# Expert routing by groups of two heads, and modulation vectors computed in pieces inside attention

## The chip, the cores and the metric

The kernel runs on one core of a Trainium2 chip. The metric is the device time of one execution in microseconds (us). PE is TensorE, ACT ScalarE, DVE VectorE, POOL GpSimd; SP is SyncE, whose queue issues most DMAs.

## What is computed

One inference step of a hybrid backbone with two layers, over 128 context tokens and 512 latent tokens of width D = 1024 (five tiles of 128 tokens). The reference, cut to what matters:

```python
for l in range(DEPTH):
    mod_ctx = split(silu(c_ctx) @ w_mod[l] + b_mod[l], 6)
    mod_lat = split(silu(c)     @ w_mod[l] + b_mod[l], 6)
    # trunk_layer, for the context tokens and for the latent tokens
    sh1, sc1, g1, sh2, sc2, g2 = mod
    h = x * (1 + sc1) + sh1
    y = token_mixing(h)       # h @ w_in, four mixers, merge gates, output projection
    x = layer_norm(alpha * x + g1 * y)
    h = x * (1 + sc2) + sh2
    y = peer(h)
    x = layer_norm(alpha * x + g2 * y)

def peer(xb):                 # per block of 128 tokens, 8 heads
    s = einsum(xb @ wq, keys)                 # (token, head, 2, 128)
    sv, si = top_k(s, 16)
    cand = sv[:, :, 0, :, None] + sv[:, :, 1, None, :]
    best, pos = top_k(cand, 16)               # 16 picks a head, 128 a token
    e, g = expert_ids(si, pos), softmax(best)
    act = gelu(einsum(u_tab[e], xb))
    return einsum(g * act, v_tab[e])
```

The modulation is one vector times a matrix of 1024 x 6144 per token group and layer. A token reads 128 rows of `u_tab` and 128 rows of `v_tab` (4 KB each), per layer.

## The kernel before

`build` runs `start_stage` once and then, for each layer: `mod_stage`, `project_stage` (w_in), `attention_stage`, `gdn_prepare`, `rwkv_prepare`, the scans, `rwkv_stage`, `merge_stage`, `project_stage` (peer_wq) and `expert_stage`. Each is a `Stage`: all engines meet at a barrier at its end, so stages follow one another.

`start_stage` copies the inputs into the scratch tensor X and writes three rows of zeros. `mod_stage` takes w_mod in 12 chunks of 512 columns (2 MB each) with two buffers, multiplies each on PE with the two conditioning vectors as weights (128x2), adds the bias on DVE, and stores all six vectors in MOD, one row per tile.

`MergeColumns` (`mc`) computes the 4096 columns of the merge gates as 80 units: 16 column chunks of 256, by five tiles. A unit is eight matrix products on PE into one PSUM bank (`multiply`), then a copy by ACT (`read_out`). SP loads a chunk of weights (1 MB, two buffers) and stores a finished chunk. The units are put between the work of other stages: 40 into attention (one per head and tile), 25 into `gdn_prepare` (five a tile), 15 into `rwkv_prepare` (three a tile). As there is one bank, a unit waits for the copy of the one before it.

In `attention_stage` the order on PE is: scores of unit u+1, then for unit u the transposes, the column unit, the product with the values. ACT does exponent, copies, and last the column copy. The SBUF tile `shift` holds a table of 4 MB by which the bias is built before the first unit.

`gdn_prepare` and `rwkv_prepare` work a tile at a time: DVE and POOL do elementwise work, ACT the nonlinear functions and the column copies in a fixed order, PE the columns (and in `rwkv_prepare` three transposes and four small products a tile).

`expert_stage`: a written order, `expert_turns`, is walked by all engines. POOL gathers rows by indirect DMA (one pick of 128 tokens, 512 KB) into 16 slots used in turn; a gather waits until the slot's former row has been used, and the first gather of a tile waits for that tile's indices (`s.idx`). A pick has a "dot" (DVE: u row times h) and, LAG = 67 picks later, a "sum" (ACT makes a diagonal of the weight, PE adds the v row into PSUM). "route" (L700 to L752) is DVE's routing of a tile, cut in 33 portions: 16 sorted halves (`top16` of 128 scores), the sums `cand`, 8 times `top16` of 256, then positions, two one-hot searches (`hot`), indices, softmax. The routing of tile 0 stands alone at the head; that of tile i+1 has one portion after every third dot of tile i. "scores" (PE and ACT) are made a tile at a time: four blocks of transposes, then four of products. At the head PE, ACT and DVE wait for all constants (`s.const`, the last being `beta`).

## Time and profile before

| | us |
|---|---|
| median of 3 runs (lowest, highest) | 9198.04 (9194.07, 9204.49) |
| the profiled execution | 9197.24 |
| its span in the trace | 9195.4 |
| PE busy | 6883.3 (75%) |
| DVE busy | 5144.9 (56%) |
| POOL busy | 3559.9 (39%) |
| ACT busy | 1684.4 (18%) |

The page's second part cuts the span in 40 equal slices. Each layer has a stretch of some eight slices in which the DMA rate stands near 410 GB/s; that is the expert stage. The stages before it are read one by one in time windows and timelines, since each has another engine that is late. "PEclk" is TensorE's granted clock as a share of 2.4 GHz.

### The profile page before, as it was taken

How to read it: one execution, taken by the hardware profiler on the slowest of the kernel's cores; microseconds unless marked ns; L12 is line 12 of the kernel's file. 1: busy time of each engine (PE TensorE's matmuls, PEld its weight loads, DVE VectorE, ACT ScalarE, POOL GpSimd, SP SyncE). 2: the span in 40 equal slices, each digit the busy share in tenths (PEclk: the TensorE clock that was granted, in tenths of full speed). 3: DMA queues.
4: the chain of work that ended last, by engine and by line, in shares of the span. 5: the costliest groups of instructions: out<-in, count | busy, mean ns of one | idle time of the engine just before them, and what ended most of it. 6: DMA issues, size and time to landing. Idle time of an engine off the chain costs nothing. (4 is left out here: it accounts for less than half of the span.)

```text
span 9195.4 us, 80768 instructions
## 1 busy us (share of the span) xinstructions
PE 6883.3 (75%) x29482; PEld 4471.9 (49%) x29482; DVE 5144.9 (56%) x7797; ACT 1684.4 (18%) x3290; POOL 3559.9 (39%) x2894
## 2 busy tenths in 40 slices
PE   6989558788771777777769895587888717777776
PEld 2878448778341223222238783487883513222222
DVE  3532657553557676675435326565535476766754
ACT  0013134311110111111100132243112101111111
POOL 1320512100213777777614205111002137777776
PEclk8989779988885999999989897798878859999999
DMA  4331531121425999999943224311214269999999
GB/s 177 119 107 57 182 137 44 50 58 33 184 82 209 383 409 400 402 409 409 374 168 129 96 64 176 137 47 47 60 56 167 75 228 385 410 406 401 410 409 360
DMA packets 705833, 1943.91 MB, mean 211 GB/s; under 512 B 135157, under 2 KB 210550, under 8 KB 700922
## 3 DMA queue, kind: packets, MB, share of 16 engines
q0 software_dynamic: 368640, 1342.34, 37.0%
q1 hardware_dynamic: 336810, 596.59, 18.4%
q8 instruction: 226, 3.70, 0.2%
q14 instruction: 157, 1.28, 0.0%
HBM read 1798.87 MB, written 146.12 MB: 212 GB/s over the span
## 5 line engine op out<-in xcount | busy, mean ns | idle before, releaser
L659 PE MATMUL expert_acc<-expert_row,expert_diag 128*128 128x512 f32 x4864 | 2377.9, 618 | 962.5 <-DMA expert_row<-in_peer_v,expert_idx 624.0
L780 DVE CUSTOM_DVE_ANT_0 expert_junk<-expert_row,expert_h 128x1024 f32<-128x1024 f32 x1280 | 1552.6, 1221 | 1052.5 <-DMA expert_row<-in_peer_u,expert_idx 1030.2
L659 PEld LDWEIGHTS expert_acc<-expert_row,expert_diag 128*128 128x128 f32 x4864 | 852.1, 192 | 2482.9 <-issue 1178.3
L626 POOL DMA_INDIRECT expert_row<-in_peer_u,expert_idx x1280 | 1229.8, 961 | 716.9 <-issue 336.1
L626 POOL DMA_INDIRECT expert_row<-in_peer_v,expert_idx x1280 | 1241.4, 970 | 471.5 <-issue 293.5
L361 POOL TENSOR_TENSOR proj_wl<-proj_w,proj_wh 128x2048 fp32r<-128x2048 f32 (+1 forms) x80 | 444.8, 5560 | 1192.8 <-DVE proj_wh L405 1192.8
L693 ACT ACTIVATE expert_diag<-expert_ident,expert_wt 128x128 f32<-128x128 f32 x1216 | 472.2, 399 | 2179.6 <-PE expert_acc L659 2099.5
L1146 PE MATMUL mcols_ps<-mcols_w,hidden_hT 128*128 128x256 f32 x2560 | 614.3, 395 | 129.4 <-ACT mcols_o L1155 111.1
L336 PE MATMUL proj_ps<-proj_wl,proj_hT 128*128 128x512 f32 (+1 forms) x1600 | 634.6, 397 | 54.9 <-issue 49.0
L336 PE MATMUL proj_ps<-proj_wh,proj_hT 128*128 128x512 f32 (+1 forms) x1600 | 630.9, 394 | 0.0
L336 PE MATMUL proj_ps<-proj_wh,proj_hTl 128*128 128x512 f32 (+1 forms) x1600 | 630.3, 394 | 0.0
L1146 PEld LDWEIGHTS mcols_ps<-mcols_w,hidden_hT 128*128 128x128 f32 x2560 | 497.1, 199 | 233.0 <-ACT mcols_o L1155 126.9
L1987 POOL TENSOR_TENSOR scan_kl<-scan_hkT,scan_ex 128x1024 f32<-128x1024 f32 x70 | 180.6, 2580 | 943.2 <-ACT scan_ex L1952 943.2
L336 PEld LDWEIGHTS proj_ps<-proj_wl,proj_hT 128*128 128x128 f32 x1600 | 305.3, 191 | 127.4 <-issue 50.6
L405 DVE SCALAR_TENSOR_TENSOR proj_wh<-proj_w,proj_dist 128x2048 fp32r<-128x2048 f32 (+1 forms) x80 | 348.4, 4355 | 2.7
L336 PEld LDWEIGHTS proj_ps<-proj_wh,proj_hT 128*128 128x128 f32 x1600 | 305.7, 191 | 67.4
L336 PEld LDWEIGHTS proj_ps<-proj_wh,proj_hTl 128*128 128x128 f32 x1600 | 304.9, 191 | 68.6
L1472 POOL TENSOR_TENSOR gprep_xs<-gprep_xs,gprep_cw 128x1536 f32<-128x1536 f32 x10 | 39.1, 3906 | 738.2 <-DMA gprep_rope<-in_rope 731.8
L940 PE MATMUL merge_ps<-merge_wb,merge_yT 128*128 128x512 f32 x640 | 299.5, 630 | 29.3 <-ACT merge_yT L1016 25.5
L401 DVE SCALAR_TENSOR_TENSOR proj_dist<-proj_w 128x2048 f32<-128x2048 f32 (+1 forms) x80 | 193.7, 2421 | 170.6 <-PE proj_ps L336 138.8
L2675 POOL TENSOR_TENSOR rw_kd<-rw_x,rw_dec 128x1024 f32<-128x1024 f32 x10 | 23.5, 2349 | 664.3 <-ACT rw_emid L2626 664.3
L349 ACT COPY proj_o<-proj_ps 128x512 f32<-128x512 f32 (+1 forms) x120 | 69.4, 584 | 1011.4 <-PE proj_ps L336 1011.4
(456 smaller groups left out, 10086.3 us busy)
## 6 DMA issues: line engine op xcount, KB each, us to landing
proj_w<-in_w_in SPq DMA_DIRECT2D x30, 2048.0 KB, 9.8
mod_w<-in_w_mod SPq DMA_DIRECT2D x24, 2048.0 KB, 7.8
mcols_w<-in_w_in SPq DMA_DIRECT2D x32, 1024.0 KB, 6.5
scratch_PR<-proj_o SPq DMA_DIRECT2D x30, 1024.0 KB, 5.3
rprep_xs<-scratch_PR SPq DMA_DIRECT2D x30, 928.0 KB, 12.4
gprep_xs<-scratch_PR SPq DMA_DIRECT2D x30, 768.0 KB, 8.8
scratch_RQ<-rprep_res SPq DMA_DIRECT2D x10, 2304.0 KB, 7.0
rw_x<-scratch_RQ SPq DMA_DIRECT2D x40, 512.0 KB, 7.2
```

What stands on the lines that cost most here:

```text
L336: mm = pe.matmul(ps[:, m, 0:width], ours[:, k, m * P:(m + 1) * P], theirs[:, b, k, 0:width], start=(k == 0 and n_product == 0), stop=(k == ...
L349: copy(o[:, b, m, 0:width], ps[:, m, 0:width]).then_inc(s, 1)
L361: pool.tensor_tensor(w_low[:, b, blocks, cols], w[:, b, blocks, cols], w_high[:, b, blocks, cols], ALU.subtract).then_inc(s_low, 1)
L401: dve.scalar_tensor_tensor(out=dist[:, :, cols], in0=w[:, b, blocks, cols], scalar=4097.0, in1=w[:, b, blocks, cols], op0=ALU.mult, op1=AL ...
L405: dve.scalar_tensor_tensor(out=w_high[:, b, blocks, cols], in0=w[:, b, blocks, cols], scalar=4097.0, in1=dist[:, :, cols], op0=ALU.mult, o ...
L626: pool.indirect_dma_start(out=slot(kind, n), out_offset=None, in_=e.peer_u if kind == "dot" else e.peer_v, in_offset=bass.IndirectOffsetOn ...
L659: mm = pe.matmul(acc[:, i % 2, c, :], diag[:, done % DIAGS, :], slot("sum", n)[:, c * CHUNK:(c + 1) * CHUNK], start=(k == 0), stop=(k == P ...
L693: act.activation(diag[:, done % DIAGS, :], ident[:], ACT.Copy, scale=wt[:, k:k + 1])\
L780: dve.tensor_tensor_reduce(junk[:, n % 2], slot("dot", n), flat(h[:]), 1.0, 0.0, ALU.mult, ALU.add, hid[:, k:k + 1]).then_inc(s.dot, 1)
L940: mm = pe.matmul(ps[:, (n_mm + half) % 4, :], lhs(c), rhs(c, cols), start=(c == 0), stop=(c == depth - 1))
L1146: mm = pe.matmul(self.ps[:, 0:self.W], self.hT[:, k, m * P:(m + 1) * P], self.w[:, c % 2, k, :], start=(k == 0), stop=(k == KD - 1))
L1987: pool.tensor_tensor(kl[:, v % 2], hkT[:], ex[:, v % 2], ALU.mult).then_inc(h.kl, 1)
```

## The change

There are four edits.

1. `mod_stage` goes. `start_stage` computes only the first two vectors (shift and scale of the first norm) of layer 0: four chunks of 512 columns, each with a buffer and bank of its own. It stores the activated conditioning vectors in the scratch tensor CS. The copies into X are issued behind the weight loads. MOD has two rows.
2. `LateModulation` computes the other four vectors of the layer and the first two of the next in 24 pieces of 256 columns, in attention: PE multiplies, DVE adds the bias (and 1 for scale vectors), SP loads weights (1 MB, ring of four, in the memory of `shift`) and biases and stores each piece.
3. In attention only 15 of the 40 units still carry a merge column unit, 24 carry a modulation piece, one carries nothing. `gdn_prepare` gets 35 units instead of 25, `rwkv_prepare` 30 instead of 15. Both get a second PSUM bank for the units, so a unit waits for the copy of the one before the last. Eight units stand ahead of the first tile in `gdn_prepare`, seven in `rwkv_prepare`; there, two of the five units of a tile stand before the small products.
4. Routing goes by groups of two heads (32 picks), 20 groups a layer, each in 11 portions. The head routes only group 0; its loads are split so that the first group's part comes first. LAG is 35. A group's scores are one block of transposes and one of products. POOL waits for the indices of each group.

The core of the diff:

```diff
@@ start_stage @@
+                for j in range(n_chunks):
+                    sp.dma_start(w[:, j], e.w_mod_first[:, j * CHUNK:(j + 1) * CHUNK]
+                                 .rearrange("(k p) n -> p k n", p=P)).then_inc(s_w[j], 16)
+                copy = Loads(sp, s_copy)
+                copy(e.X[0:CTX, :], e.x_prompt)
+                copy(e.X[CTX:, :], e.x_sample)
...
+                out(e.CS, c_in[:])
                 sp.wait_ge(s_scaled, 1)
+                out(e.MOD[:, 0:FIRST], mod[:])
...
+class LateModulation:
+    W = 256
+    COUNT = 6 * D // W
+    RING = 4
...
+    def load_w(self, sp, f):
+        b = f % self.RING
+        if f >= self.RING:
+            sp.wait_ge(self.s_mm, f - self.RING + 1)
+        sp.dma_start(self.w[:, b], self.e.w_mod_late[self.l][:, f * self.W:(f + 1) * self.W]
+                     .rearrange("(k p) n -> p k n", p=P)).then_inc(self.s_w[b], 16)
...
+    def multiply(self, pe, f):
+        b = f % self.RING
+        if f == 0:
+            pe.wait_ge(self.s_c, 16)
+        pe.wait_ge(self.s_w[b], 16 * (f // self.RING + 1))
+        if f:
+            pe.wait_ge(self.s_kept, f)
+        for k in range(KD):
+            mm = pe.matmul(self.ps, self.c[:, k, :], self.w[:, b, k, :], start=(k == 0), stop=(k == KD - 1))
+        mm.then_inc(self.s_mm, 1)
...
@@ expert_turns @@
-HALF_PICKS = PICKS // 2
-LAG = HALF_PICKS + 3
-PORTIONS = 33
+GROUP_HEADS = 2
+GROUP = GROUP_HEADS * TOPK
+LAG = GROUP + 3
+PORTIONS = 11
+AHEAD = GROUP // 2
...
+    if n < AHEAD:
+        return PORTIONS + -(-PORTIONS * (n + 1) // AHEAD)
+    return min(PORTIONS * GROUPS, 2 * PORTIONS + PORTIONS * (n + 1 - AHEAD) // GROUP)
...
     yield "scores", 0
+    yield "scores", 1
+    for p in range(PORTIONS):
+        yield "route", (0, p)
     yield "hidden", 0
     yield "shifted", 0
...
+        if n % GROUP == AHEAD - 6 and g + 2 < GROUPS:
+            yield "scores", g + 2
+        if i < TILES:
+            while routed < routed_after(n):
+                yield "route", (routed // PORTIONS, routed % PORTIONS)
+                routed += 1
...
@@ expert_stage @@
+                sp.dma_start(flat(q[:, 0:BLOCK]), rows(e.QH, 0)[:, 0:BLOCK * P]).then_inc(s.q0, 16)
+                sp.dma_start(ident[:], e.ident).then_inc(s.ident, 16)
+                sp.dma_start(keys[:, 0:BLOCK], e.keys_t[l][:, 0:BLOCK]).then_inc(s.keys0, 16)
...
-                    if kind == "dot" and n % PICKS == 0:
-                        pool.wait_ge(s.idx, tile_of(n) + 1)
+                    if kind == "dot" and n % GROUP == 0:
+                        pool.wait_ge(s.idx, n // GROUP + 1)
...
@@ MergeColumns and the stages that carry it @@
-        if f:
-            pe.wait_ge(self.s_kept, f)
+        before = f if other is None else f - 1
+        if before > 0:
+            pe.wait_ge(self.s_kept, before)
...
-NA_FILL, GDN_FILL, RWKV_FILL = 8 * TILES, 5 * TILES, 3 * TILES
+NA_FILL, GDN_FILL, RWKV_FILL = 3 * TILES, 7 * TILES, 6 * TILES
+COLUMN_UNITS = [u for u in range(NA_H * TILES) if u % 13 < TILES and u < 39]
+MOD_UNITS = [u for u in range(NA_H * TILES) if u not in COLUMN_UNITS][:LateModulation.COUNT]
...
@@ attention_stage @@
+                sp.wait_ge(s_bias, NT)
+                for f in range(late.RING):
+                    late.load_w(sp, f)
+                    late.load_bias(sp, f)
...
@@ gdn_prepare @@
+        n_first, n_each = 8, (8, 6, 6, 5, 2)
...
@@ rwkv_prepare @@
+        FIRST, EARLY, LATE = 7, 2, 3
...
                     pe.transpose(pt[0:64, 2 * P:3 * P], xs[:, 1, o0 + P:o0 + 192], ident[:]).then_inc(s.t, 1)
+                    for f in range(begin(m), late):
+                        mc.multiply(pe, f, other)
                     pe.wait_ge(s.tc, 2 * m + 2)
...
@@ build @@
-            mod_stage(nc, e, l)
```

## Rows read from the trace of the kernel before

**Rows 1.** Windows: start:end us, busy us (x count) by engine, clock, DMA share, GB/s.

```profile
624.70:932.80 308.10, 277.91 (x1460) 236.13 (x1460) 75.92 (x169) 94.62 (x228) 0.00 (x0) 0.92 0.25 76
932.80:1092.70 159.90, 100.40 (x400) 79.30 (x400) 107.35 (x71) 32.35 (x50) 87.19 (x30) 0.85 0.48 169
1092.70:1279.60 186.90, 91.80 (x295) 59.55 (x295) 116.23 (x110) 49.00 (x94) 48.41 (x10) 0.68 0.46 178
2785.30:2880.60 95.30, 24.36 (x96) 20.07 (x96) 66.19 (x211) 10.49 (x18) 0.04 (x1) 0.50 0.26 95
3090.00:4400.00 1310.00, 1000.59 (x2142) 368.87 (x2140) 843.20 (x1724) 218.48 (x545) 971.60 (x1008) 0.98 1.02 406
```

**Rows 2.** Windows of 30 us inside the first layer's expert stage.

```profile
2970.00:3000.00 30.00, 0.00 (x0) 0.00 (x0) 29.28 (x66) 0.00 (x0) 16.27 (x16) 0.50 0.85 283
3450.00:3480.00 30.00, 24.70 (x76) 14.91 (x75) 12.29 (x20) 7.94 (x18) 13.25 (x15) 0.72 0.88 335
3810.00:3840.00 30.00, 27.42 (x63) 11.36 (x62) 16.03 (x30) 5.74 (x17) 22.98 (x24) 1.00 1.01 394
```

**Rows 3.** Timeline of the expert stage's head: start us, us, engine, line, operation.

```profile
2803.35 1.11 PE L641 MATMUL expert_pt<-expert_ident,expert_q 128*128 128x128 f32 x4 [24.28 <-DMA expert_beta<-in_ln_b]
...
2812.26 0.30 DVE L705 MAX8 expert_sv<-expert_sc 128x8 f32<-128x128 f32 x1 [6.44 <-ACT expert_sc L678]
...
2841.73 2.29 DVE L717 TENSOR_TENSOR expert_cand<-expert_sv 128x2048 f32<-128x2048 f32 x1
...
2865.72 2.29 DVE L737 TENSOR_TENSOR expert_hot<-expert_partf,expert_iota 128x2048 f32<-128x2048 f32 x1
...
2880.56 1.11 POOL L626 DMA_INDIRECT expert_row<-in_peer_u,expert_idx  x1 [139.14 <-DVE expert_idx L747]
```

**Rows 4.** Timeline of SP's DMA queue at the modulation stages.

```profile
22.53 85.56 SPq L168 DMA_DIRECT2D mod_w<-in_w_mod  x12
...
131.13 0.37 SPq L109 DMA_DIRECT2D proj_ident<-in_ident  x1
...
4603.98 0.35 SPq L109 DMA_DIRECT2D mod_c_in<-in_c_cols  x1
...
4717.02 0.37 SPq L109 DMA_DIRECT2D proj_ident<-in_ident  x1
```

**Rows 5.** Timeline of PE, first and last pair of modulation chunks.

```profile
30.68 15.89 PE L193 MATMUL mod_ps<-mod_w,mod_c_in 128*2 128x512 f32 x32 [30.68 <-DMA mod_w<-in_w_mod]
...
108.46 13.89 PE L193 MATMUL mod_ps<-mod_w,mod_c_in 128*2 128x512 f32 x32 [0.91 <-DMA mod_w<-in_w_mod]
```

**Rows 6.** Timeline of PE in attention, a latent and a context unit.

```profile
746.99 3.62 PE L1146 MATMUL mcols_ps<-mcols_w,hidden_hT 128*128 128x256 f32 x16
...
896.65 0.33 PE L1273 MATMUL na_pt<-na_ident,na_s 128*128 128x128 f32 x1 [0.27 <-ACT na_s L1322]
```

**Rows 7.** Timeline of ACT in gdn_prepare: prologue's end, last column copy.

```profile
957.98 0.24 ACT L1496 ACTIVATE gprep_gates<-gprep_ab 128x40 f32<-128x40 f32 x1
...
1084.11 0.37 ACT L1155 COPY mcols_o<-mcols_ps 128x256 f32<-128x256 f32 x1 [3.81 <-PE mcols_ps L1146]
```

**Rows 8.** Timeline of rwkv_prepare: SP after tile 0, PE after a pause.

```profile
1167.39 2.67 SPq L2178 DMA_DIRECT2D rprep_xs<-scratch_PR  x3
...
1217.84 2.08 PE L2274 MATMUL rprep_ps<-rprep_w,rprep_loraT 64*128 64x512 f32 x4 [7.01 <-ACT rprep_res L2249]
...
1223.38 4.91 PE L1146 MATMUL mcols_ps<-mcols_w,hidden_hT 128*128 128x256 f32 x16
```

**Rows 9.** DMA issues at the expert stage's head: KB each, median us to landing.

```profile
expert_q<-scratch_QH SPq DMA_DIRECT2D x2, 1024.0 KB, 4.9
```

**Rows 10.** Timeline of DVE and POOL during routing, expert stage.

```profile
3715.67 2.29 DVE L737 TENSOR_TENSOR expert_hot<-expert_partf,expert_iota 128x2048 f32<-128x2048 f32 x1
...
3716.38 2.39 POOL L626 DMA_INDIRECT expert_row<-in_peer_v,expert_idx  x1 [0.30 <-issue]
...
3719.07 0.94 POOL L626 DMA_INDIRECT expert_row<-in_peer_u,expert_idx  x1 [0.31 <-issue]
```

More of the change, by code:

```diff
@@ L210, in _ @@
                     dve.wait_ge(s_mm, j + 1)
-                    dve.tensor_tensor(mod[:, cols], ps[0:2, j % 2, :], bias[:, cols], ALU.add).then_inc(s_add, 1)
+                    dve.tensor_tensor(mod[:, cols], ps[0:2, j, :], bias[:, cols], ALU.add).then_inc(s_add, 1)
                 dve.wait_ge(s_add, n_chunks)
-                for part in (1, 4):
-                    ins = dve.tensor_scalar(mod[:, part * D:(part + 1) * D], mod[:, part * D:(part + 1) * D],
-                                            1.0, None, ALU.add)
-                    if part == 1:
-                        step(ins)
@@ L538, in expert_stage @@
         s = named(**{n: st.sem(n) for n in
-                     "const x q mod gate out t qT mm sc best exp idx g h dot cub tanh wt diag sum add read var std new "
+                     "ident q0 keys0 keys const affine x q mod gate out t qT mm sc best exp idx g h dot cub tanh wt diag sum add read var std new "
                      "dve".split()})
@@ L709, in top16, with route @@
                     step(dve.max_index(i16[:, 8:16], v16[:, 8:16], rest))
-                def route(i):
-                    for b in range(HP):
-                        dve.wait_ge(s.sc, 4 * i + b // 4 + 1)
-                        top16(sc[:, b, :], left[:], sv[:, b, :], si[:, b, :])
+                def route(g):
+                    tile, here = g // IN_TILE, of_group(g)
+                    dve.wait_ge(s.sc, g + 1)
+                    for b in range(BLOCK):
+                        top16(sc[:, g % 2, b, :], left[:], sv[:, b, :], si[:, b, :])
                         yield
@@ L1137, in store, with bank, multiply @@
           .then_inc(self.s_out[c % 2], 16)
-    def multiply(self, pe, f):
+    def bank(self, f, other):
+        return (self.ps if other is None or f % 2 == 0 else other)[:, 0:self.W]
+    def multiply(self, pe, f, other=None):
         c, m = f // TILES, f % TILES
@@ L1154, in read_out @@
             act.wait_ge(self.s_out[c % 2], 32 * (c // 2))
-        act.copy(self.o[:, c % 2, m, :], self.ps[:, 0:self.W]).then_inc(self.s_kept, 1)
+        act.copy(self.o[:, c % 2, m, :], self.bank(f, other)).then_inc(self.s_kept, 1)
     def stored(self, sp):
@@ L1444, in _ @@
                 load(2)
+                c = NA_FILL // TILES
+                for _ in range(EARLY_COLUMNS):
+                    mc.store(sp, c)
+                    mc.load(sp, c + 2)
+                    c += 1
                 for m in range(TILES):
@@ L1449, in _ @@
                         load(m + 3)
-                    c = NA_FILL // TILES + m
-                    mc.store(sp, c)
-                    mc.load(sp, c + 2)
+                    if c < (NA_FILL + GDN_FILL) // TILES:
+                        mc.store(sp, c)
+                        mc.load(sp, c + 2)
+                        c += 1
                 sp.wait_ge(s.q, 2)
@@ L1496, in _ @@
                 act.activation(gates[:, :, 8:16], ab[:, :, 8:16], ACT.Sigmoid).then_inc(s.q, 1)
+                for f in range(n_first):
+                    mc.read_out(act, NA_FILL + f, other)
                 for m in range(TILES):
+                    done = NA_FILL + n_first + sum(n_each[:m])
                     act.wait_ge(s.conv, m + 1)
@@ L2193, in _ @@
                 load(2)
+                c_first = (NA_FILL + GDN_FILL) // TILES
+                mc.store(sp, c_first)
+                mc.load(sp, c_first + 2)
                 for m in range(TILES):
@@ L2260, in _ @@
             def _(pe):
+                for f in range(NA_FILL + GDN_FILL, begin(0)):
+                    mc.multiply(pe, f, other)
                 pe.wait_ge(s.weights, 16 * 10)
                 for m in range(TILES):
+                    late = begin(m) + (EARLY if m else 0)
                     xs = xs3[:, m % 3]
@@ L2276, in _ @@
                     pe.matmul(ps[:, 3, :], loraT[:, 1, :], g2[:], start=True, stop=True).then_inc(s.mm, 1)
-                    for f in range(RWKV_FILL // TILES):
-                        mc.multiply(pe, NA_FILL + GDN_FILL + RWKV_FILL // TILES * m + f)
+                    for f in range(late, begin(m + 1)):
+                        mc.multiply(pe, f, other)
             @block.vector
```

382 lines of the change are left out of this document (212 added, 170 removed).

## The prediction

> **What bounds the kernel now.** No engine bounds the whole span: the stages follow one another behind barriers, so I read the page's 40 slices first, then one window per stage, then the timeline of the engine that is late in it. In the stage windows the reader should see three sorts of stage [rows 1]. In attention PE is busy 278 of 308 us: PE is the bound. In the two preparations nobody is (PE 100 of 160 and 92 of 187 us, DVE 107 and 116): there a chain runs through DVE, ACT and PE in their fixed orders. In the expert stage's steady part the DMA share is 1.02 and 406 GB/s flow: the gathers are the bound, and 1280 of them (671 MB) need about 1640 us a layer however they are ordered. Ahead of them lie 95.3 us with DMA nearly idle. Inside, two losses show [rows 2]: early windows in which DVE is full (29.3 of 30 us) while only 283 GB/s flow, and windows where the second kind of work on PE (more, smaller instructions) stands with 335 to 394 GB/s. The head's timeline [rows 3] tells what the 95 us are: the first transposes wait for `beta`, the last of twelve loads, until 2803.35; DVE routes a whole tile from 2812.26 on; the first gather starts at 2880.56. Last, SP's queue shows each modulation stage as a stretch in which nothing else runs [rows 4].
>
> The sum below is made against the profiled execution, 9197.2 us (span 9195.4), which is 0.8 us under the median of the three runs; so it serves for the median as it is.
>
> **Modulation of layer 1: -113 us.** The stage runs from 4603.98 to 4717.02 [rows 4] and is removed whole; the barrier before it stays as that before the projection. Its products reappear in attention (below).
>
> **Start and modulation of layer 0: -84 us.** The projection began at 131.13. Now four chunks are left. From the first weight DMA's issue to the first product it took 22.53 to 30.68, 8.2 us [rows 4, 5]; issued at about 2.5 us, behind three small loads, that gives 10.7. The first pair of chunks takes 15.9 us and a warm pair 13.9 [rows 5], so the products end at 40.5. From the last product's end (108.46 + 13.89 = 122.35) to the next stage it was 8.8 us; two stores instead of six and one scaling fewer make that about 6.3. The stage ends near 47. The X copies (2.6 MB) stand behind 8.4 MB of weights: 11 MB at 406 GB/s is 27 us, done before. Bounds: 78 (a slow first chunk) to 88.
>
> **Attention: -5 us a layer.** 24 pieces replace column units. A record of 512 columns took 13.89/32 = 0.43 us with two-column weights [rows 5], so a 256-column one 0.22; a column unit's 16 records took 3.62 us, 0.23 each [rows 6]. The price on PE is the same, and in the 32 latent units PE has no gap, so nothing changes there; that ACT no longer copies is worth nothing. In the context units PE waits 0.27 us for the exponent, which ACT makes behind the column copy [rows 6]: that goes in seven units (2 us), and the last unit carries nothing (3.5 us). DVE gains an addition of a 2x256 piece per unit, ahead of its wait for the exponent; queued behind it are the reciprocal and the row scaling, and PE's next values wait for those. DVE is busy 76 of 308 us, so they have 2 us and more to spare. SP gains three issues a unit. Weights come at 1 MB per unit of about 6.5 us, 160 GB/s, three units ahead. If that cover is gone each piece waits some us: bounds -8 to +10.
>
> **gdn_prepare: -4 us a layer.** 35 units at 3.46 us (746.99 to 750.45, [rows 6]) are 121 us of PE in a stage of 160. ACT cannot copy before its prologue ends at 958.2 [rows 7]; two units are done by then (two banks), 33 more at 3.5 us give 1075. Before, the last copy was at 1084.11 [rows 7], and it set the end. But ACT must copy eight units before the first sigmoid, which comes 13 us later than before; that delay stays for three tiles (DVE and POOL have slack of their own there) and shrinks to about 5 us at the end, because the last tile carries two units. DVE then ends near 1081, and the stage 4 us earlier. SP's third early column store stands ahead of the first tile's store; I find it served just before. Bounds -8 to +10.
>
> **rwkv_prepare: -10 us a layer.** Fifteen more units, 52 us of PE. Seven run before the first tile is loaded: free. Of the five per tile two stand where PE waited 7.0 us for ACT [rows 8]: two units are 6.9 us, free. They also remove the pause after which PE ran slowly: the four small products took 5.5 us and the first unit 4.91 us instead of 3.6 at full clock [rows 8, 6]; the stage's mean granted clock is 0.68 [rows 1]. With the second bank three units take 10.4 instead of about 13 us. A tile's turn, before 7.0 + 5.5 + 13 and some 1.5 us of ACT, 27 us, so falls to about 23, where DVE (116/5 = 23 us a tile [rows 1]) becomes the next limit. Against it: column chunk 13 is now loaded behind tile 3's rows, issued at 1167.39 after tile 0 is done [rows 8], and is needed near 1178; I give 6 to 8 us back. Four turns of 4 us less 7 make 10. Bounds -18 to +8.
>
> **Expert head: -67 us a layer.** The first group needs 256 KB of q and keys. The 1 MB load of q landed 4.9 us after issue [rows 9]; I take 2789.5 for q0, ident and keys0. From the first transposes to the first MAX8 it was 8.9 us with four blocks of transposes ahead of the first products [rows 3]; with one it is 4.5, so 2794. Routing a tile took 68.3 us (2812.26 to 2880.56): 29.5 for sixteen halves, 2.3 for `cand`, 21.7 for eight heads and small steps, 14.8 for the one-hot search and indices. All but the fixed part of some 40 instructions shrinks to a quarter: 17.1 + 2.4 = 19.5 us. The first gather starts at 2813.5. Bounds: 60 to 70.
>
> **After the head: 0.** DVE bounds the start in both. Before, 283 GB/s are 1.85 us a gather [rows 2], of which a third of a portion is 0.6, so a dot is about 1.2. Before, 67 dots go by before a sum, some 121 us until 84 gathers are out (107 us of DMA): 14 us plus landing lost. Now the first 16 dots carry 19.6 us of routing, the next 20 carry 0.6 each: 79 us until 52 gathers are out (67 of DMA), about 12 us plus landing. Equal within the bounds of -8 and +10.
>
> **Score blocks: -10 us a layer.** A tile's scores hold PE for some 17 us (an estimate: 8.9 us to the first block of scores [rows 3], three more of 2 to 3 us), about what 16 slots cover, and PE is behind already: three windows of the first layer's stage lie at 335 to 394 GB/s [rows 2], together 10 us under 406. A quarter of it holds PE 4.5 us, which slots cover.
>
> **Steady part: 0.** Group routing takes 4 x 19.6 = 78 us of DVE per tile instead of 68, and the waits for exponent, tanh and indices come four times as often. Between two groups' indices lie 82 us of gathers; DVE has 38 us of dots, 20 of routing and some 7 of the rest. The indices of a group are due nine dots (23 us) before POOL needs them. The nearest cover is thin on POOL: 1008 gathers, 971.6 us busy [rows 1] and a gap of 0.30 after each, fill 1274 of 1310 us.
> A gather that meets a one-hot tensor_tensor of 2.29 us takes 2.39 instead of 0.94 us [rows 10]; pieces of 0.6 us meet fewer gathers and hold each for less, so grouping frees POOL a little. The Trainium skill (SBUF — State Buffer, "Who interferes with whom") says the contrary on both counts: copies, casts and tensor_scalar in two-port modes keep GpSimd from writing descriptors, tensor_tensor doesn't (the page marks that as inferred). Row and rule differ on tensor_tensor, and the row decides for it; on the short casts no row here decides, and that is rival 1.
>
> **The sum.** 113 + 84 + 2 x (5 + 4 + 10 + 67 + 10) = 389; 9197 - 389 = 8808 us, 4.2% less.
>
> **The rivals.**
> 1. POOL becomes the bound of the steady part. Fifteen further sets of some ten short DVE instructions a layer, each of 0.25 us, would hold POOL up to 38 us, against 36 of slack; with the lumps it costs 20 us a layer: 8848. For it: the thin slack. Against: short instructions rarely meet a gather's start. Chance 0.12.
> 2. The preparations stretch, since ACT's order, not PE's time, sets them: half of the displaced units' 86 us shows, 43 a layer, and the gains of 14 are gone: 8808 + 28 + 86 = 8922. For it: the sigmoid behind eight copies. Against: PE's own total fits with 40 us to spare. Chance 0.08.
> 3. The head's gain is given back: DVE, full in the early windows, makes the start so slow that gathers reach full rate as late as before: 8808 + 134 = 8942. Against: the count above. Chance 0.05.
> 4. Slower than before: the gathers drain at each group, because POOL's in-order wait for indices comes before DVE has made them, DVE itself waiting for ACT's exponent behind ACT's diagonals. A full drain is 16 slots of 1.29 us and a landing such as the 4.9 us [rows 9], 25.5 us, at 38 boundaries: 970 us, 9778. It decides from 10.2 us a boundary (389/38). Against: 23 us of lead. Chance 0.03.
>
> **How the numbers follow.** The forecast, 8808, has 0.72. The range takes in rival 1, a bound of the preparations either way (up to 25 us) and of the expert stage (up to 30): 8755 to 8885. It leaves out rivals 2 to 4 and the ends. About 0.2%, 18 us, is what a measurement can tell from no change. Faster by more: 0.96; within it: 0.01; slower by more: 0.03.
>
> **What would show it.** The projection's first DMA near 47 us; no gap between the first layer's last X store and the second's projection beyond 6.5 us; attention near 303 us with PE without gaps; preparations near 156 and 177 us; 28 us from the expert stage's first DMA to the first gather; no window under 400 GB/s after the start. Wrong it would be by gathers of 1 us and more on average (rival 1), ACT idle before column copies with DVE idle before the sigmoid (rival 2), a long wait of POOL for `expert_idx` after the first (rival 4).

## The result, and the profile after

The changed kernel takes 8828.6 us (median of four runs, 8815.9 to 8833.0) against 9199.5 us for the kernel before in the same measurement: a ratio of 0.9600 with a 95% interval of 0.9586 to 0.9614, 4.0% faster. The forecast was 8808, its range 8755 to 8885. The profiled execution took 8815.9 us, its span is 8813.8.

Windows of the changed kernel (columns as in [rows 1]): attention, the two preparations, the expert stage up to its first gather, and from there to its end.

```profile
541.68:843.09 301.41, 280.15 (x1444) 191.12 (x1444) 87.19 (x200) 87.20 (x202) 0.00 (x0) 0.92 0.42 133
843.09:999.52 156.43, 125.56 (x560) 109.02 (x560) 109.31 (x71) 35.79 (x60) 87.33 (x30) 0.92 0.56 195
999.52:1184.55 185.03, 133.53 (x535) 104.15 (x535) 121.97 (x110) 54.21 (x108) 48.79 (x10) 0.85 0.56 208
2675.98:2703.75 27.77, 9.29 (x36) 7.53 (x36) 17.90 (x65) 4.92 (x8) 0.00 (x1) 0.50 0.58 211
2703.75:4422.63 1718.88, 1249.87 (x2700) 466.72 (x2700) 1203.83 (x2734) 268.99 (x711) 1219.46 (x1280) 0.96 1.00 397
```

Against [rows 1]: attention has about the same PE time in 6 us less; gdn_prepare has 25 us more of PE in 3.5 us less; rwkv_prepare 42 us more of PE in hardly less time (185.0 for 186.9), which is the one large miss; the head has shrunk from 95.3 to 27.8 us.

SP's queue at the start, and across the first layer's end:

```profile
1.86 9.87 SPq L148 DMA_DIRECT2D start_w<-in_w_mod_first  x4
...
41.01 0.22 SPq L109 DMA_DIRECT2D scratch_MOD<-start_mod  x1
...
43.81 0.37 SPq L109 DMA_DIRECT2D proj_ident<-in_ident  x1
...
4414.76 0.32 SPq L659 DMA_DIRECT2D scratch_X<-expert_t  x1
4422.63 0.35 SPq L109 DMA_DIRECT2D proj_ident<-in_ident  x1
```

The projection starts at 43.81 instead of 131.13, and between the layers no modulation stage is left [rows 4]. The expert stage's head, as PE's, DVE's and POOL's timelines show it:

```profile
2679.75 1.12 PE L702 MATMUL expert_pt<-expert_ident,expert_q 128*128 128x128 f32 x4 [9.99 <-DMA expert_ident<-in_ident]
2684.34 0.29 DVE L766 MAX8 expert_sv<-expert_sc 128x8 f32<-128x128 f32 x1 [19.43 <-ACT expert_sc L739]
2703.75 1.10 POOL L685 DMA_INDIRECT expert_row<-in_peer_u,expert_idx  x1 [71.39 <-DVE expert_idx L809]
```

The first transposes start 3.8 us after the stage's first DMA (18.1 before, [rows 3]), the top-16 search at 8.4, and routing the first group takes 19.4 us.

A stage's length below is the time from its first DMA to that of the next stage (for the last expert stage, to the issue of the last copy of the output); where two numbers stand, they are layer 0 and layer 1.

```
term                         forecast    measured
modulation, layer 1          -113        -113.0
start and modulation         -84         -87.3
attention, a layer           -5          -5.6 / -4.2
gdn_prepare                  -4          -3.5 / -3.5
rwkv_prepare                 -10         -1.9 / -1.6
expert head                  -67         -67.5 / -67.8
expert, from first gather    -10         -4.5 / -7.3
all other stages, both       0           -13.9
sum                          -389        -381.6 (span)
```

The -13.9 lies in stages that no edit but a load's row touches. The executions below show these stages differing by as much with the same code.

### The profile page after: what moved, and what is told of

The parts are those of the page before. It is cut to its first block and busy times, and to the rows that moved or that the text cites. A ratio compares the mean times of both kernels' runs of the same rounds, so it can differ in the third digit from the quotient of the medians.

```text
span 8813.8 us, 83153 instructions
## 1 busy us (share of the span) xinstructions
PE 6911.6 (78%) x30058; PEld 4513.9 (51%) x30058; DVE 5228.3 (59%) x8462; ACT 1683.1 (19%) x3369; POOL 3526.7 (40%) x2894
## 3 DMA queue, kind: packets, MB, share of 16 engines
q1 hardware_dynamic: 367154, 604.87, 19.5%
## 5 line engine op out<-in xcount | busy, mean ns | idle before, releaser
L722 PE MATMUL expert_acc<-expert_row,expert_diag 128*128 128x512 f32 x4992 | 2441.5, 620 | 887.5 <-DMA expert_row<-in_peer_v,expert_idx 570.2
L722 PEld LDWEIGHTS expert_acc<-expert_row,expert_diag 128*128 128x128 f32 x4992 | 880.7, 193 | 2425.5 <-issue 1349.0
L841 DVE CUSTOM_DVE_ANT_0 expert_junk<-expert_row,expert_h 128x1024 f32<-128x1024 f32 x1280 | 1554.2, 1221 | 904.9 <-DMA expert_row<-in_peer_u,expert_idx 848.8
L685 POOL DMA_INDIRECT expert_row<-in_peer_v,expert_idx x1280 | 1221.3, 954 | 502.3 <-issue 285.3
L1213 PE MATMUL mcols_ps<-mcols_w,hidden_hT 128*128 128x256 f32 x1504 | 351.7, 388 | 32.0 <-PEq L85 23.2
L1213 PEld LDWEIGHTS mcols_ps<-mcols_w,hidden_hT 128*128 128x128 f32 x1504 | 291.3, 196 | 75.3 <-issue 25.9
L1003 PE MATMUL merge_ps<-merge_wb,merge_yT 128*128 128x512 f32 x640 | 297.9, 627 | 27.1 <-ACT merge_yT L1079 25.5
L395 DVE COPY proj_o<-proj_ps 128x512 f32<-128x512 f32 (+1 forms) x80 | 53.8, 676 | 358.3 <-PE proj_ps L382 358.3
```

Source lines behind the costliest of these rows:

```text
L395: copy(o[:, b, m, 0:width], ps[:, m, 0:width]).then_inc(s, 1)
L685: pool.indirect_dma_start(out=slot(kind, n), out_offset=None, in_=e.peer_u if kind == "dot" else e.peer_v, in_offset=bass.IndirectOffsetOn ...
L722: mm = pe.matmul(acc[:, i % 2, c, :], diag[:, done % DIAGS, :], slot("sum", n)[:, c * CHUNK:(c + 1) * CHUNK], start=(k == 0), stop=(k == P ...
L841: dve.tensor_tensor_reduce(junk[:, n % 2], slot("dot", n), flat(h[:]), 1.0, 0.0, ALU.mult, ALU.add, hid[:, k:k + 1]).then_inc(s.dot, 1)
L1003: mm = pe.matmul(ps[:, (n_mm + half) % 4, :], lhs(c), rhs(c, cols), start=(c == 0), stop=(c == depth - 1))
L1213: mm = pe.matmul(self.bank(f, other), self.hT[:, k, m * P:(m + 1) * P], self.w[:, c % 2, k, :], start=(k == 0), stop=(k == KD - 1))
```

## The experiments

**The expert stage alone.** The kernel before, with the new `expert_turns` and `expert_stage` put in and nothing else.

> The kernel before with the new expert stage alone (routing in groups of two heads, its shorter head, its loads); modulation stages, attention and preparations are those of before. Theory: the parts are additive, so this gives what the two expert stages gave between the two profiles (72.0 and 75.1 us) and nothing else: about 147 us less than before, 9052 us, with 27.5 to 28 us from the stage's first DMA to the first gather. The terms put down for it before the result were 67 + 10 a layer, 154 us, 9045. Rival: part of the expert stage's gain comes from the other edits (MOD stored by two rows, less modulation traffic), or is given back where the next stage is an unchanged modulation stage: a gain under 130 us.

Measured: 9040.0 us (9038.4 to 9057.9) against 9177.9 for the kernel before on the same chip, 138 us less; the ratio is 0.9854 (0.9834 to 0.9874), which is 116 to 152 us. The 147 of the theory lie inside, but so do gains under the rival's 130; the stage lengths decide. Its expert stages last 1747.9 and 1745.0 us (1746.7 and 1743.0 in the changed kernel, 1818.7 and 1818.1 before), 71 and 73 us less, and the first gather comes 27.6 and 27.3 us after the first DMA. So the routing's gain is its own and needs none of the other edits. This kernel also has the preparations of before, at 156.2, 158.7 and 186.9, 188.2 us, and the merge of before, at 315.6 and 314.5 us, where the profile of before had 320.9 twice: the drop of merge that I had not forecast is scatter between executions, and so is that of the scan (535.4 before, 528.6 here with the same code). Over twelve executions of kernels with the new preparations the scan read 527 to 534 us, `rw` 474 to 485, the merge 315 to 319. All projections, scans, `rw` and merges together take 3995.8 us in the profile of before, 3982.1 in that of the changed kernel, 3982.6 here and 3980 to 3998 in the twelve: the -13.9 is scatter.

**rwkv_prepare: the column chunks ahead of the wait.** The changed kernel shows this on PE and in SP's queue:

```profile
1094.47 6.08 PE L1213 MATMUL rprep_other<-mcols_w,hidden_hT 128*128 128x256 f32 x16 [8.98 <-DMA mcols_w<-in_w_in]
...
1122.97 5.49 PE L1213 MATMUL mcols_ps<-mcols_w,hidden_hT 128*128 128x256 f32 x16 [4.23 <-DMA mcols_w<-in_w_in]
```

```profile
1072.69 0.33 SPq L2313 DMA_DIRECT2D scratch_RQ<-rprep_res  x1
1073.07 2.68 SPq L2289 DMA_DIRECT2D rprep_xs<-scratch_PR  x3
1075.79 1.26 SPq L1198 DMA_DIRECT2D scratch_PR<-mcols_o  x1
1077.10 1.29 SPq L1199 DMA_DIRECT2D scratch_PR<-mcols_o  x1
1078.57 0.79 SPq L1191 DMA_DIRECT2D mcols_w<-in_w_in  x1
```

SP comes to the load of chunk 13 only after tile 0 is done, behind a 2.3 MB store and three loads of 0.9 MB; PE waits for it until 1094.47, and likewise for chunk 14. The edit:

```diff
                 for m in range(TILES):
+                    c = c_first + m + 1
+                    mc.store(sp, c)
+                    if (c + 2) * TILES < mc.COUNT:
+                        mc.load(sp, c + 2)
                     sp.wait_ge(s.done, m + 1)
 ...
-                    c = c_first + m + 1
-                    mc.store(sp, c)
-                    if (c + 2) * TILES < mc.COUNT:
-                        mc.load(sp, c + 2)
```

> The changed kernel with one edit in rwkv_prepare: SP stores a column chunk and loads the next one before it waits for the tile, not after it. Theory: the two waits of PE for column weights in each of these stages (8.98 us at 1085.5 and 4.23 us at 1118.7 in layer 0) are why the stage lost only 1.9 us of the 10 forecast; without them the stage falls from 185.0 to about 173 us (12, bounds 9 to 13) in each layer, the kernel by 24 us to about 8805. Rival: the chain of DVE and ACT through the tiles sets the end and PE's waits only fill its slack: the waits go, the stage stays within 4 us of 185, the kernel within 8 us.

Measured: 8804.4 us (8798.1 to 8819.7). The ratio to the kernel before, 0.9596 (0.9577 to 0.9615), does not tell it from the changed kernel's 0.9600; the stage lengths do, and so do root_later and ahead_24 below, taken beside it with the old order in this stage, at 8823.9 and 8819.5. The two waits are gone and the stage lasts 177.4 and 178.1 us: 7.6 and 7.1 less, neither the 12 of the theory nor the under 4 of the rival. Of the 13.2 us of waits a good half was on the path. What holds it now stands in DVE's timeline (first fence) and POOL's (second) of this kernel:

```profile
1113.85 0.69 DVE L2436 SCALAR_TENSOR_TENSOR rprep_a<-rprep_a,rprep_vec 128x512 f32<-128x512 f32 x1
1114.58 4.48 DVE L2438 SCALAR_TENSOR_TENSOR rprep_res<-rprep_a,rprep_xs 128x512 f32<-128x512 f32 x1
1119.09 4.48 DVE L2440 TENSOR_TENSOR rprep_t<-rprep_xs,rprep_res 128x512 f32<-128x512 f32 x1
```

```profile
1114.21 4.29 POOL L2332 TENSOR_TENSOR rprep_xs<-rprep_xs 128x1856 f32<-128x1856 f32 x1 [20.30 <-DMA rprep_xs<-scratch_PR]
1118.58 4.43 POOL L2333 TENSOR_TENSOR rprep_xs<-rprep_xs,rprep_mu 128x1856 f32<-128x1856 f32 x1
```

The same kind of instruction takes 0.69 us when POOL is idle and 4.48 when it starts beside one of POOL's: it ends 0.56 us after POOL's, as if it ran only then. The Trainium skill (SBUF — State Buffer, "Who interferes with whom") says that a tensor_tensor with both inputs in SBUF contends with GpSimd's reads and that the loser blocks fully; by that rule the trace agrees, 4.48 for 0.69 us.

**The difference on DVE.** chunk_first, and for tiles 3 and 4 DVE does POOL's two instructions:

```diff
-                for m in range(TILES):
+                for m in range(3):
                     ...
                     step(pool.tensor_tensor(xs[:, 2, :], xs[:, 2, :], xs[:, 1, :], ALU.subtract))
 ...
-                    dve.wait_ge(s.next, m + 1)
+                    if m < 3:
+                        dve.wait_ge(s.next, m + 1)
+                    else:
+                        step(dve.tensor_tensor(xs[:, 2, :], xs[:, 2, :], xs[:, 1, :], ALU.subtract))
+                        step(dve.tensor_tensor(xs[:, 2, :], xs[:, 2, :], mu[:, 1, :], ALU.mult))
```

> chunk_first with one more edit in rwkv_prepare: the two 128x1856 instructions that form the next row's difference are done by DVE instead of POOL for tiles 3 and 4. In chunk_first DVE instructions of 0.69 us took 2.56, 4.47, 4.48 and 4.48 us while POOL's tensor_tensor of 4.1 to 4.4 us ran, 13.2 us lost; DVE doing the work itself takes 4 x 2.09 = 8.4 us. Theory: DVE is the bound of the stage now, so it falls by 4 to 5 us from 177.4 and 178.1, the kernel by 8 to 10 us from chunk_first. Rival: DVE has slack there and POOL's work was free; the stage is then as long as before or up to 8 us longer.

Measured: 8789.6 us (8782.4 to 8792.6), stages of 170.1 and 170.4 us. That is 7.3 and 7.7 less than chunk_first, more than the 4 to 5 expected; DVE's turn per tile fell from 25.7 and 27.7 to 24.3 us twice (transposes to transposes), 4.8 us, and the rest came behind the last transposes, where PE's units follow a shorter pause. So DVE's time is what bounds these two turns: it has more work of its own, POOL holds it no longer, and the time falls. Behind the last transposes another bound stands: DVE waits 8.38 us for ACT there (10.60 in chunk_first).

**The changed kernel again,** beside the last three kernels of this section.

> The changed kernel itself, once more, beside the three kernels below: 8815 to 8830 us. It also shows how far stages that no edit touches differ from one execution to another (the scan read 528 to 536 us, the merge 314 to 321 in the executions so far), which is what the drops of merge_stage (3.5 and 3.0 us, not forecast) have to be read against.

Measured: 8819.9 us (8805.0 to 8829.4), ratio to before 0.9598 (0.9585 to 0.9612). gdn_prepare 153.9 and 153.5, rwkv_prepare 184.6 and 185.2, merge 317.5 and 318.7, expert 1746.3 and 1742.8. Against it next_on_dve is 30 us (0.34%) faster, and the two stages account for 29.3 of them. In four profiled executions with one and the same expert stage (the changed kernel twice, chunk_first, next_on_dve) it lasted 1746.3 to 1748.3 us in layer 0 and 1742.8 to 1744.5 in layer 1, so a difference of up to 2 us of this stage shows nothing.

**The price of a byte among the gathers.** The steady stretch runs at 409 GB/s. DMA issues by SP between the first and the last gather of layer 0, first of the kernel before, then of the changed one (columns: count, KB each, us to landing):

```profile
expert_q<-scratch_QH SPq DMA_DIRECT2D x2, 1024.0 KB, 8.0
```

```profile
expert_q<-scratch_QH SPq DMA_DIRECT2D x4, 1024.0 KB
...
expert_shift<-scratch_MOD SPq DMA_DIRECT2D x1, 512.0 KB, 7.1
expert_scale<-scratch_MOD SPq DMA_DIRECT2D x1, 512.0 KB, 9.4
```

Since the gathers start earlier, 3 MB of loads that used to fall into the head now stand among them. The experiment adds more of the kind:

```diff
+                    if i + 1 < TILES:
+                        for j in range(4):
+                            if i or j >= 2:
+                                sp.wait_ge(s_spare[j % 2], 16 * ((4 * i + j) // 2))
+                            sp.dma_start(spare[:, j % 2], e.keys_t[l][:, 0:HP // 2]).then_inc(s_spare[j % 2], 16)
```

> The changed kernel with 16 further loads of 512 KB (8.39 MB a layer, half of the keys into a spare buffer, four behind the store of each of the tiles 0 to 3, inside the stretch of the gathers). Theory: in that stretch the DMA engines are the bound at 409.5 GB/s, so every byte moved into it costs its own time: 8.39 MB are 20.5 us a layer, 41 us in all, 8866 to 8872 us; the same price explains why the changed kernel, which loads 3 MB more between its first and last gather (q of tile 1 and 2 in 1 MB loads, shift and scale), gave back 7.7 us a layer there. Rival: the gathers leave gaps that such loads fill; then under 10 us in all.

Measured: 8869.0 us; expert stages of 1769.2 and 1764.9, 22.9 and 22.1 us over changed_again for 8.39 MB, 2.7 us a MB. There are no gaps that hide a transfer. At the full rate of 409.5 GB/s the changed kernel's 3 MB (3.15 million bytes) are 7.7 us a layer, at the measured price 8.4; this is worked out from the price, no run takes the 3 MB away.

**Later routing, and rival 4 at its own place.** `AHEAD` is where in a group of 32 dots the next one's routing ends; the changed kernel has 16.

```diff
-AHEAD = GROUP // 2
+AHEAD = 24
```

> The changed kernel with the routing of a group ending 8 dots later (AHEAD 24 for 16; its score block moves along). The indices then come one dot (2.6 us) before POOL needs them instead of nine. Theory: nine dots of lead are more than needed; no drain, POOL's waits for the indices stay under a few us each and the 16 transfers under way cover them, and the start gains, since the first dots carry less routing: the DMA time lost in the first 200 us falls from 14.5 to about 11 us a layer, so the kernel is 0 to 8 us faster. Rival 4 of the forecast: with its lead gone POOL stops at each of the 38 group boundaries and the gathers drain, from some us up to 25.5 us a boundary: 100 us and more slower.

> The changed kernel with the routing of a group ending 14 dots later (AHEAD 30 for 16): its indices come about five dots after POOL asks for them. Rival 4 of the forecast at its own place: POOL then waits at each of the 38 boundaries. Theory: POOL's wait is 5 dots of 2.58 us, 13 us, in which the 16 transfers under way (20.6 us of DMA time) drain but don't run out, so the loss is what the queue cannot refill: POOL writes a gather in 1.24 us and the engines need 1.28, so it never catches up and each boundary costs what it lost, 0 to 5 us; 0 to 190 us in all, I take 60: 8880 us. If the drain is whole, as the rival has it (25.5 us a boundary), 970 us. If nothing drains, 8815 to 8825.

Measured: 8819.5 us (8803.1 to 8826.5) with 24, the expert stages 1745.6 and 1741.9, 0.7 and 0.9 less than in changed_again, which is within the scatter; 8844.6 us with 30, the stages 1752.2 and 1747.9, 5.9 and 5.1 more. POOL's waits in the changed kernel (first fence) and with 30 (second), both layers together:

```profile
  DVE expert_idx L809: 142.6, 2
...
DMA to landing us min/median/max: 4.2/16.5/24.6
```

```profile
  DVE expert_idx L809: 326.0, 40
...
DMA to landing us min/median/max: 4.3/7.8/14.9
```

142.6 us are the two waits of the heads. With 24 there are two more, of 12.2 us each, at the first boundary of either layer. With 30, POOL waits 183.4 us more at 38 boundaries, 4.8 us each, and the stages together grow by 11 us, 0.3 a boundary. The gather in the median lands 7.8 us after its issue instead of 16.5: the queue gives up what it had piled up. Part of the small price is this queue: from the first gather's issue to the last it is 10.8 and 11.1 us more than in changed_again, and 4.9 and 6.2 us of this come back behind the last gather. Nine dots of lead are not needed, one is enough. Rival 4's full drain (25.5 us a boundary) does not come where POOL waits for the indices at every boundary; but the wait was 4.8 us, not the 13 of my expectation, so a wait as long as the queue's 20.6 us was not tried. My 60 us for this kernel were too much as well.

**What holds POOL while it writes a gather.** Behind every second dot one extra instruction on DVE; nothing reads its output.

```diff
+                        if n % 2 and n >= PICKS:
+                            if extras:
+                                dve.wait_ge(s_extra, extras)
+                            dve.tensor_copy(moved[:], still[:]).then_inc(s_extra, 1)
+                            extras += 1
```

extra_adds has `dve.tensor_tensor(moved[:], still[:], still[:], ALU.add)` in its place.

> The changed kernel with one extra VectorE copy of 128x768 f32 from SBUF to SBUF behind every second dot from tile 1 on (256 a layer, about 0.6 us each); nothing reads the copy. With extra_adds it separates what keeps GpSimd from writing a gather's descriptors. By this case's row (a gather of 2.39 us across a tensor_tensor of 2.29 us) any VectorE instruction may do it; by the Trainium skill (SBUF - State Buffer, Who interferes with whom) a copy does and a tensor_tensor does not. Expected of both views here: about a third of the gathers that meet a copy are stretched by up to 0.6 us, the gathers' mean rises from 0.95 to about 1.0 us, and the time by 0 to 20 us a layer (rival 1's price), since POOL had 2 us of slack in 30.

> The same with an extra tensor_tensor addition of 128x512 f32, both operands in SBUF (0.69 us each), in place of the copy. If the row rules, gathers are stretched as with the copies (mean near 1.0 us) and the time rises as there; if the page rules, the gathers keep their 0.95 us and the time rises only by what VectorE loses, under 5 us a layer. VectorE goes from 22 to about 26 of 30 us busy in both.

Measured: 8825.6 us and 8838.9 us; expert stages 1748.7, 1744.8 with copies and 1749.7, 1746.1 with additions, 2 and 3 us over changed_again, of which the copies' 2 are hardly beyond the scatter. DVE and POOL of extra_adds, then of extra_copies:

```profile
3310.25 0.69 DVE L849 TENSOR_TENSOR expert_moved<-expert_still 128x512 f32<-128x512 f32 x1
...
3310.39 1.36 POOL L686 DMA_INDIRECT expert_row<-in_peer_u,expert_idx  x1 [0.31 <-DVE expert_hid L844]
3312.05 0.94 POOL L686 DMA_INDIRECT expert_row<-in_peer_v,expert_idx  x1 [0.30 <-issue]
```

```profile
3301.45 0.56 DVE L849 COPY expert_moved<-expert_still 128x768 f32<-128x768 f32 x1
...
3301.60 1.21 POOL L686 DMA_INDIRECT expert_row<-in_peer_u,expert_idx  x1 [0.31 <-DVE expert_hid L844]
```

A gather that starts inside either is longer by what was left of it less some 0.13 us: here 0.42 us longer with 0.55 left, and 0.27 with 0.41 left. Sorted by what DVE ran at their start, over both layers: 276 gathers inside an addition have a mean of 1.10 us, 312 inside a copy 1.05, 1162 inside a dot (one operand in SBUF, one in PSUM) 0.94, those inside MAX8, FIND_INDEX8, a reduce or a short cast (128x64) 0.94, those with DVE idle 0.94. So both hold it, and the row of the forecast [rows 10] was right. The inference of the Trainium skill (SBUF — State Buffer, "Who interferes with whom") that a tensor_tensor does not hold the writing of descriptors, which I had weighed there, gives no hold for the additions; the trace has one, and the measurement decides. A gather also reads its indices (`expert_idx`) from SBUF, and no run separates whether that reading or the writing is held. And it is cheap: a layer's 256 more instructions cost some 3 us at most, where rival 1 had 20 us for 150 shorter ones.

**Dips at the tile ends.** Behind the start the changed kernel still has windows under 400 GB/s, first a window with one of them, then POOL and PE in another (after tile 1, L841 is the dot, L722 the sum):

```profile
3783.00:3813.00 30.00, 22.59 (x52) 9.54 (x53) 26.33 (x50) 5.74 (x14) 20.02 (x21) 0.89 0.97 378
```

```profile
3460.77 0.93 POOL L685 DMA_INDIRECT expert_row<-in_peer_u,expert_idx  x1 [2.54 <-DVE expert_hid L841]
3463.94 1.96 POOL L685 DMA_INDIRECT expert_row<-in_peer_v,expert_idx  x1 [2.24 <-PE expert_acc L722]
```

```profile
3459.88 7.79 PE L722 MATMUL expert_acc<-expert_row,expert_diag 128*128 128x512 f32 x12 [4.21 <-ACT expert_diag L754]
```

PE waits for diagonals, which stand on ACT behind the square root, which waits for DVE. Two kernels test two causes: root_later puts the root behind three more diagonals; split_lump also cuts DVE's mean and norm in two.

```diff
-        if k == LAG + 6 and i:
-            yield "norm", i - 1
+        if k == LAG + 7 and i:
+            yield "std", i - 1
+        if k == LAG + 9 and i:
+            yield "norm", i - 1
 ...
-                    elif kind == "mean":
+                    elif kind == "std":
                         act.wait_ge(s.var, n + 1)
```

split_lump has the root at `LAG + 7` as well, the norm's last instruction one dot behind the rest, and the mean's statistics one dot behind its sum:

```diff
+        if k == LAG + 5 and i:
+            yield "mean2", i - 1
 ...
+                    elif kind == "mean2":
                         for c in range(2):
                             step(dve.bn_stats(stats[:, c, :], t[:, c * CHUNK:(c + 1) * CHUNK]))
```

> The changed kernel; in the expert stage ACT's square root for a tile's norm stands behind three more diagonals of the next tile's sums (and the norm two dots later), nothing else. Theory: the dips of the DMA rate at the tile ends (386, 378, 386 GB/s in the 30-us windows at 3453, 3783, 4113) come from ACT, which waits for DVE's variance ahead of the diagonals: PE stood 4.21 us, POOL 2.54 and 2.24 us at 3458 to 3464. Without it these dips go, from 10 to 12 us of lost DMA time behind the start of a layer about 6 go, and the kernel is 8 to 12 us faster (8817 to 8821). Rival: DVE's own lump (mean and norm, 7.5 us of DVE between two dots) is the cause; then the dips stay and the time is within 3 us of the changed kernel's.

> The changed kernel with the tile's mean and norm in the expert stage cut in two pieces each, a dot or more apart, and ACT's square root between them. The run root_later took PE's wait of 4.21 us away and the dips stayed, POOL now waiting 3.92 us for DVE's dot. Theory left over: DVE's lump of mean plus a portion of routing (5.8 us between two dots) makes POOL wait for a slot. With pieces of at most 3.1 us the dips at the tile ends go: DMA time lost behind the start falls from 11.8 and 10.7 us to about 6 a layer, the kernel is 8 to 12 us faster than the changed kernel. Rival: it is DVE's total in these stretches (25 to 26 of 30 us), not its order; then the same time within 3 us.

Measured: 8823.9 us (8820.0 to 8825.7) and 8826.3 us (8823.5 to 8836.0): nothing gained. In root_later PE no longer waits there, but POOL waits for DVE's dot instead:

```profile
3470.06 0.93 POOL L688 DMA_INDIRECT expert_row<-in_peer_u,expert_idx  x1 [3.92 <-DVE expert_hid L844]
```

In windows of 10 us I count as lost what the rate is short of 409.5 GB/s. Behind the first 200 us that is 11.8 and 10.7 us in the changed kernel and 10.3 and 9.8 in changed_again, 9.9 and 9.6 in root_later, 10.4 and 10.5 in split_lump. Both theories fall. DVE's total in these windows, 25 to 26 of 30 us, was what was left of the ideas I had. By itself it does not make a dip: extra_copies has such a window at the full rate, and the window after it stands at 409 as well.

```profile
3693.00:3723.00 30.00, 24.92 (x54) 9.78 (x55) 26.36 (x59) 4.88 (x15) 22.68 (x25) 0.94 1.03 409
```

With DVE fuller throughout, the loss behind the start is larger all the same, 14.5 and 13.3 us with copies, 13.0 and 15.3 with additions. And not every dip lies at a tile's end. The lowest window of layer 0 in the changed kernel follows a group's score block, with DVE at 21.8 us; its window, then PE and POOL:

```profile
4053.00:4083.00 30.00, 24.05 (x60) 9.84 (x60) 21.82 (x52) 6.36 (x16) 20.80 (x22) 1.00 0.98 374
```

```profile
4055.29 0.60 PE L702 MATMUL expert_pt<-expert_ident,expert_q 128*128 128x128 f32 x4
...
4058.69 7.13 PE L722 MATMUL expert_acc<-expert_row,expert_diag 128*128 128x512 f32 x16 [0.97 <-ACT expert_diag L754]
```

```profile
4060.95 1.43 POOL L685 DMA_INDIRECT expert_row<-in_peer_v,expert_idx  x1 [3.00 <-PE expert_acc L722]
```

The block keeps PE from its sums for 3.3 us, and POOL waits 3.0 us for a slot. Of the 11.8 and 10.7 us about 3.6 and 2.2 are lost behind score blocks with no tile end near; most of the rest lies at the tile ends, and what makes it stays open.

**All four edits.** chunk_first, next_on_dve, split_lump and `AHEAD` 20.

> chunk_first, next_on_dve, split_lump and AHEAD 20 in one kernel. If the parts add up: 15 to 24 for the chunks, 8 to 10 for the difference on DVE, 8 to 12 for the split, 2 for the routing's later end: 8780 to 8795 us, 30 to 45 us under the changed kernel on the same chip.

Measured: 8787.8 us (8786.1 to 8802.9), ratio to before 0.9569 (0.9556 to 0.9582), 32 us under changed_again. Its preparations carry this (170.7 twice); the expert stages give 1.7 and 2.0 us, no more than the scatter. Between it and next_on_dve no difference can be told, so next_on_dve, the smaller edit, is the better version: 8789.6 us.

## Why the prediction was right, and where it was not

- **The total.** By the medians the kernel gained 370.9 us, 18 less than the 389 forecast. The profiled pair, 381.6, is nearer only because the stages that no edit touches happened to be 13.9 us shorter; without them it is 367.7. What is short is rwkv_prepare (by 16.5 us over both layers) and the expert stage behind its first gather (by 8.2).
- **Modulation of layer 1, start.** As forecast; only the gap from the last X store to the projection is 7.9 us, not the 6.5 I had named. The start came out 3 us better: from the first weight DMA to the first product it took 8.2 us and the products ended at 39.5, but the stage ended 4.3 us after them, not 6.3 to 8.8.
- **Attention and gdn_prepare.** -5 and -4 a layer against -4.9 and -3.5. In the executions since, gdn_prepare read 153 to 156 us (156 to 160 with the old code). The pieces and the units find the room that the windows of before showed; rival 2, which had the preparations 43 us a layer longer than before, does not come.
- **rwkv_prepare.** The mechanisms were there (the four small products behind two units took 3.1 us, not the 5.5 of before, and the stage's mean granted clock rose from 0.68 to 0.85), two sizes and a bound were wrong. "Four turns of 4 us less": the turns from one set of small products to the next, the waits for columns taken off, were 29.6, 24.3, 23.7 and 21.8 us against 29.3, 27.2, 27.2 and 27.3; 11.6 us, not 16, since the first gives nothing. (And 16 less 7 is 9, not the 10 put down.) "6 to 8 us back" for chunk 13: it was 9.0 for it and 4.2 for chunk 14, which stands in the queue in the same way and which I had not followed; so the turns gained less than the two waits took, and the stage is shorter by the 3.5 us behind its last small products. And "DVE (116/5 = 23 us a tile) becomes the next limit" took DVE's busy time for its turn; with the waits gone it was 25.7 and 27.7, held by POOL; next_on_dve shows this.
- **Expert head.** -67 against -67.5 and -67.8; the routing of a group took 19.4 us for the 19.5 forecast. ("DMA nearly idle" in the old head was a share of 0.26 [rows 1].)
- **"After the head: 0"** was wrong by 16 us and hidden by two others. DMA time lost in the first 200 us behind the first gather is 31.2 and 29.8 us before, 14.5 and 14.6 after. PE's first sums:

```profile
3007.06 24.59 PE L659 MATMUL expert_acc<-expert_row,expert_diag 128*128 128x512 f32 x52 [126.72 <-ACT expert_diag L693]
```

```profile
2778.08 10.80 PE L722 MATMUL expert_acc<-expert_row,expert_diag 128*128 128x512 f32 x20 [77.36 <-ACT expert_diag L754]
```

  The first line is of the kernel before, 126.5 us after its first gather (I had counted 121), the second of the changed one, 74.3 us (79 counted). But I had 14 us lost before against 12 after. In the kernel before 22.7 us were lost by the first sum, not 14, and I stopped the count there, while the rate stayed low for some 70 us more, at a total of 31.
- **"Score blocks: -10".** The loss behind the start was 9.8 and 12.0 us before, all but 0.7 of it in dips at the score blocks; it is 11.8 and 10.7 in the changed kernel. A group's score block keeps PE from its sums for 3.3 us, less than the 4.5 forecast, but "which slots cover" is wrong: some 3.6 us in layer 0 are still lost behind score blocks, and most of the rest is lost at the tile ends, where hardly any was before. The term is worth nothing, and "no window under 400 after the start" was wrong.
- **The term that was missing:** 3 MB more among the gathers, +7.7 to +8.4 us a layer by the price that more_bytes measured. The three together (-16 at the start, 0 at the score blocks, +8 of bytes) are -8; measured -4.5 and -7.3, forecast -10. The total was right here by luck of signs.
- **Rival 1** does not come: its sign was gathers of 1 us and more on average, and they went from 0.961 and 0.970 us (u and v rows) to 0.950 and 0.954, so grouping freed POOL a little, as forecast. Its price for a short instruction was too dear by far. **Rival 3** is out (the start lost less, not more). **Rival 4** is out: POOL waits for indices at the two heads alone.

## What to carry to other kernels

When a stage is bound by DMA from its first to its last transfer, count the bytes that an edit moves into that stretch at the full rate, even if no engine waits for them; and count the loss at its start until the rate is full, not until the first consumer runs. When work is moved into a stage with a hand-ordered DMA queue, follow every load of the moved work through that queue, not the first one alone. A lead of a few slots in front of a deep queue is worth little by itself: measure how late a producer may be before paying for more lead.

## What the runs showed of the hardware that I had not expected

- A DVE instruction of 0.69 us with both operands in SBUF that starts beside a tensor_tensor of 4.3 to 4.4 us on POOL takes 4.48 us. Doing POOL's work on DVE (2.09 us for POOL's 4.1 to 4.4) was the faster way, 7.5 us of a stage of 178.
- A gather that starts inside a copy or a two-operand addition on DVE waits for its end (0.27 us with 0.41 left, 0.42 with 0.55); inside a dot with one operand in PSUM, a MAX8, a FIND_INDEX8 or a reduce it doesn't (0.94 us).
- The DMA queue behind POOL swallowed 38 pauses of 4.8 us each for 11 us of time in all; the median from issue to landing fell from 16.5 to 7.8 us.
